# The first of two softmax weight operations of the last mixer, made by ScalarE in place of VectorE

## The edit

ScalarE gets a function c_first_weight(m), called right behind the exponentials of block m: it waits for the reciprocal (C_rd) and for the transposes of the block before (C_T), and writes m_w as a copy of m_p scaled by the first reciprocal. VectorE's operation that did this, with its wait, is taken out; its second operation waits for the same semaphore count as before.

```diff
+            def c_first_weight(m):
+
+                act.wait_ge(*after("C_rd", 2 * m))
+                if m:
+                    act.wait_ge(*after("C_T", m - 1))
+                A(m_w[:], m_p[:, 0, :], ACT.Copy, scale=c_rden[m % 2][:, 0:1]).then_inc(S["C_w"], 1)
+
...
                         if m < 16:
                             c_exps(m)
+                            c_first_weight(m)
...
                 V.reciprocal(rden, c_den[m % 2]).then_inc(S["C_rd"], 1)
                 dve.wait_ge(*after("C_rd", 2 * m))
                 V.tensor_scalar(rden[:, 1:2], rden[:, 1:2], small[:, 56:57], None, ALU.mult).then_inc(S["C_rd"], 1)
-                if m:
-                    dve.wait_ge(*after("C_T", m - 1))
-                V.tensor_scalar(m_w[:], m_p[:, 0, :], rden[:, 0:1], None, ALU.mult).then_inc(S["C_w"], 1)
                 dve.wait_ge(*after("C_w", 2 * m))
                 dve.wait_ge(*after("C_rd", 2 * m + 1))
                 V.scalar_tensor_tensor(out=m_w[:], in0=m_p[:, 1, :], scalar=rden[:, 1:2], in1=m_w[:],
```

## The program it belongs to

```python
def block(qblk):
    s = jnp.einsum('bqhmd,bkhmd->bhmqk', qblk, k, preferred_element_type=jnp.float32)
    p = jax.nn.softmax(s, axis=-1)
    w = p[:, :, 0] - lam * p[:, :, 1]
    return jnp.einsum('bhqk,bkhe->bqhe', w.astype(v.dtype), v)
```

## Baseline

| what | value |
|---|---|
| median of 3 executions | 2411.87 us (2411.75 to 2412.1) |
| the profiled execution's own time | 2412.52 us |
| its span | 2410.7 us, mean granted TensorE clock 0.995 |
| busy in the span: PE, DVE, ACT | 2348.6, 1458.4, 1055.3 us (97%, 60%, 44%) |
| 1866 to 1975 us, the 16 blocks: PE, DVE, ACT busy | 101.22, 90.82, 58.06 of 109.00 us, clock 0.97 |

### One profiled run, no edit

How to read it: one execution, slowest core, us unless ns; L and a number is a source line. 1 busy time by engine, 2 the same in 40 slices (tenths; PEclk the granted TensorE clock), 3 DMA queues, 4 the chain that set the end, 5 groups by cost and what they waited for, 6 DMA issues and landing times.

```text
span 2410.7 us, 30958 instructions
## 1 busy us (share of the span) xinstructions
PE 2348.6 (97%) x11342; PEld 1987.2 (82%) x11342; DVE 1458.4 (60%) x2073; ACT 1055.3 (44%) x1562; POOL 0.2 (0%) x4
## 2 busy tenths in 40 slices
PE   7899999999999999999999999999999989999999
PEld 5788888888888886888888878888866667888887
DVE  7777777757566677867556664433466875533333
ACT  5655555544223247854223333222347555332233
POOL 0000000000000000000000000000000000000000
PEclk9999999999999999999999999999999999999999
DMA  4222222224344531024444523323312112233231
GB/s 154 74 80 81 80 79 79 79 88 175 133 166 159 175 119 62 1 82 154 167 147 157 175 83 106 106 96 105 105 62 79 53 44 70 79 105 113 89 114 70
DMA packets 71246, 249.57 MB, mean 104 GB/s; under 512 B 9824, under 2 KB 10336, under 8 KB 70752
## 3 DMA queue, kind: packets, MB, share of 16 engines
q1 hardware_dynamic: 68912, 247.28, 29.5%
q10 hardware_dynamic: 2224, 0.79, 0.1%
HBM read 245.94 MB, written 2.10 MB: 103 GB/s over the span
## 4 chain that ended last, share of the span: by engine, by line
PE 88%; DVE 6%; ACT 3%; issue 2%; DMA 0%; ACTq 0%; SPq 0%; DVEq 0%
PE psum L438 26%; PE psum L439 26%; PE psum L440 26%; PE psum L502 2%; PE psum L856 1%; DVE w_lo L1697 1%; PE psum L555 1%; DVE nrm L1674 1%; PE psum L533 1%; PE psum L562 1%; PE psum L910 1%; PE psum L960 0%; DVE x L2211 0%; DVE h_lo L1667 0%; ACT w_hi L1040 0%
## 5 line engine op out<-in xcount | busy, mean ns | idle before, releaser
L438 PE MATMUL psum<-h_hi,w_hi 128*128 128x512 f32 x1768 | 684.4, 387 | 9.1 <-DVE w_lo L1697 4.5
L439 PE MATMUL psum<-h_lo,w_hi 128*128 128x512 f32 x1768 | 671.2, 380 | 0.0
L440 PE MATMUL psum<-h_hi,w_lo 128*128 128x512 f32 x1768 | 671.0, 380 | 0.0
L1040 ACT ACTIVATE w_hi<-raw 128x1024 fp32r<-128x1024 f32 x385 | 403.0, 1051 | 466.0 <-PE psum L440 456.5
L1697 DVE TENSOR_TENSOR w_lo<-raw,w_hi 128x1024 fp32r<-128x1024 f32 x385 | 466.5, 1221 | 139.6 <-ACT w_hi L1040 138.0
L438 PEld LDWEIGHTS psum<-h_hi,w_hi 128*128 128x128 f32 x1768 | 335.1, 190 | 69.3 <-issue 9.6
L440 PEld LDWEIGHTS psum<-h_hi,w_lo 128*128 128x128 f32 x1768 | 334.8, 189 | 47.8
L439 PEld LDWEIGHTS psum<-h_lo,w_hi 128*128 128x128 f32 x1768 | 335.1, 190 | 47.4 <-issue 2.6
L2189 DVE TENSOR_TENSOR s_s<-s_g,psum 128x512 f32<-128x512 f32 x44 | 37.1, 843 | 276.1 <-issue 218.7
L438 PE MATMUL psum<-f_hi,w_hi 128*128 128x512 f32 x512 | 194.0, 379 | 0.0
L439 PE MATMUL psum<-f_lo,w_hi 128*128 128x512 f32 x512 | 194.0, 379 | 0.0
(11 more groups left out here) (340 smaller groups left out, 3271.2 us busy)
## 6 DMA issues: line engine op xcount, KB each, us to landing
raw<-stream SPq DMA_DIRECT2D x385, 512.0 KB, 3.5
ada_raw<-ada_in SPq DMA_DIRECT2D x72, 512.0 KB, 4.1
x<-x_in SPq DMA_DIRECT2D x2, 1024.0 KB, 6.6
out<-x SPq DMA_DIRECT2D x8, 256.0 KB, 2.4
a_mask<-mask_in SPq DMA_DIRECT2D x1, 1024.0 KB, 9.9
crow<-crow_in SPq DMA_DIRECT2D x2, 512.0 KB, 5.1
gatew<-gate_in ACTq DMA_DIRECT2D x2, 256.0 KB, 3.5
a_cos<-rope_in SPq DMA_DIRECT2D x1, 256.0 KB, 7.8
```

The lines of the kernel that those rows point to most:

```text
L438: nc.tensor.matmul(o, whi, xh, start=start, stop=False)
L439: nc.tensor.matmul(o, whi, xl, start=False, stop=False)
L440: return nc.tensor.matmul(o, wlo, xh, start=False, stop=stop)
L1040: A(w_hi[:, slot(u0), :], raw[:, slot(u0), :], ACT.Copy).then_inc(S["hi"], 1)
```

## A guess before measuring

In parts of this stretch the softmax chain over VectorE and ScalarE, not TensorE's matmuls, was taken to set the end. Slides of 5.3 us plus 0.1 us for handovers made 5.4 us: 2417.3 us, range 2413.8 to 2420.3.

## On the chip

The edit hardly moved the run time (+0.39%).

The kernel with the change took 2422.78 us (median of 6 runs, 2421.26 to 2423.72) against 2412.13 us of the kernel before (6 runs, 2411.75 to 2414.43): 10.65 us more, a ratio of 1.0039 with a 95% interval of 1.0028 to 1.005. That is slower, as forecast, but outside the forecast range (2413.8 to 2420.3).

What follows compares the result with a forecast made beforehand.

Steps and rivals of the forecast that it cites:

- VectorE gains no free time: VectorE loses its first weight operation, 0.48 us, but its next operation needs the result at once, so little time is freed.
- The chain from the reciprocal to the second operation stays about 0.85 us, with a copy of 0.60 to 0.64 us: Reciprocal 0.17 us, ScalarE operation 0.60 to 0.64 and two handovers: again about 0.85 us, at most 0.05 us longer.
- The tail slides by about 0.9 us, and TensorE waits for it at five places, 5.3 us in all: ScalarE's work behind the exponentials slides; unabsorbed: 0.9 us third block, 0.7 and 1.2 at rotations, 0.9 fourteenth, 1.6 last two.
- 0.9 us in the fourteenth block: One of five places where nothing absorbs the slide of ScalarE's later work: about 0.9 us of the 5.3 us.
- In the other blocks TensorE's matmuls hide it.: Outside the five counted places, the slide of ScalarE's work behind the exponentials is hidden by TensorE's matmuls and costs nothing.

## Afterwards

### Why the prediction was right in direction and too small

The forecast was 2417.3 us, 5.4 us slower; measured were 10.65 us, outside its range. (Blocks are counted from 0.) The main cause of the 10.65 us is that ScalarE's own later work slides. In the traces ScalarE takes its operations in the program's order: o_hi, which needs nothing of the copy, started 0.10 us after the start of block 11's last accumulator read before the change, and 1.07 us after it with the copy ahead. Placed right behind the exponentials, the copy makes ScalarE wait until VectorE reaches the reciprocal (0.2 to 1.4 us a block) and then work 0.72 us. Everything behind it starts later: the evacuations, the squares, the logarithms of the norm, and the split whose w_hi VectorE needs, in some blocks, ahead of the next block's maximum. With this wait and a copy of that size on ScalarE, but a result that nobody reads and VectorE's two operations as before, the kernel was 7.85 us slower than before. The wait without a copy cost 3.46 us, a copy without the wait 4.48 us. The change in six blocks without such a tail cost 0.67 us, within noise.

Point by point:

- *VectorE gains no free time.* Right. Its second operation needs the copy at once. VectorE's 0.48 us operation became a wait of 0.54 us in each of 16 blocks, 8.6 us in all. That sum looks like the loss and is not: it stands where VectorE worked before.
- *The chain from the reciprocal to the second operation stays about 0.85 us, with a copy of 0.60 to 0.64 us.* Mis-sized: it is 0.92 to 0.96 us, against 0.81 to 0.85 before, and not at most 0.05 us longer, because the copy takes 0.721 us. The 0.64 us row that the estimate came from (o_hi) has no scale from a tile; the copy reads its scale from one. The Trainium skill's page "ScalarE: Activation LUTs", section "What ACT_TABLE_LOAD costs", gives about 93 ns more for each such per-partition operand; the trace agrees (0.721 us against 0.612 to 0.635 us for o_hi). It matters little: where this chain sets the end, it adds about 0.1 us a block.
- *The tail slides by about 0.9 us, and TensorE waits for it at five places, 5.3 us in all.* Right for these places. The loss is how much later a block's second weight operation starts in the trace after than in the trace before. It grew by 0.89 us between blocks 1 and 2, 1.04 between 3 and 4, 1.22 between 8 and 9, 0.95 between 11 and 12, and 1.65 between 13 and 15, 5.75 us together. (The prediction put 0.9 us in the fourteenth block, block 13; the traces have 0.12 us there and the 0.95 us one block earlier.) With the change in the six blocks 1, 3, 8, 11, 13 and 14 alone the kernel was 6.46 us slower; its trace lost 2.54 us behind block 8 instead of 1.22, with TensorE's clock at half, so not all of the 6.46 us need be slides.
- *"In the other blocks TensorE's matmuls hide it."* This is the step that failed: the prediction put the slides in all other blocks at nothing. Between blocks 6 and 7 the loss grew by 0.38 us, and behind blocks 7, 9 and 10 by 0.93, 0.90 and 0.97 us: 3.18 us. Behind the exponentials of 7, 9 and 10 stand ScalarE operations that TensorE itself waits for, a logarithm that frees a PSUM bank (blocks 7 and 10) and a square that is to be summed (block 9). They looked hidden because TensorE did not wait for them before; their slack, from ScalarE's end to TensorE's start, was 0.46 to 0.56 us, and they slid by 1.15 to 1.63 us. With the change in blocks 7, 9 and 10 alone the kernel was 2.35 us slower. The 0.38 us between blocks 6 and 7 stand in the trace of the unread copy too.

The slack could be read from the trace before. These are its rows of blocks 7, 9 and 10: the last accumulator read of block 7, then for each block the logarithm or square and the TensorE operation that needs it done:

```profile
1911.92 0.21 ACT L1545 ACTIVATION_READ_ACCUMULATOR m_p<-psum,small 128x1 f32 x1
1912.01 0.70 ACT L1068 ACTIVATE rst<-psum,cols 128x512 f32<-128x512 f32 x1
...
1913.17 0.60 PE L502 MATMUL psum<-ident,m_tmp 128*128 128x128 f32 x4
...
1925.47 0.60 ACT L1551 ACTIVATE sq<-psum 128x512 f32<-128x512 f32 x1
...
1926.63 1.02 PE L971 MATMUL psum<-sq,ones 128*128 128x512 f32 x2
...
1932.11 0.69 ACT L1068 ACTIVATE rst<-psum,cols 128x512 f32<-128x512 f32 x1
...
1933.27 1.02 PE L498 MATMUL psum<-m_tmp,rotm 128*128 128x512 f32 x2
```

Block 7's logarithm ended at 1912.71, and TensorE's transposes started at 1913.17: 0.46 us of slack, and no wait in the row. In blocks 9 and 10 it was 0.56 and 0.47 us. These are the rows of block 7 after the change:

```profile
1915.06 0.21 ACT L1545 ACTIVATION_READ_ACCUMULATOR m_p<-psum,small 128x1 f32 x1
1916.15 0.72 ACT L1553 ACTIVATE m_w<-m_p,small 128x512 f32<-128x512 f32 x1 [0.88 <-DVE small L2318]
1916.78 0.67 ACT L1068 ACTIVATE rst<-psum,cols 128x512 f32<-128x512 f32 x1
...
1917.59 0.63 PE L502 MATMUL psum<-ident,m_tmp 128*128 128x128 f32 x4 [1.12 <-ACT rst L1068]
```

The logarithm starts 1.72 us after the last accumulator read began, where it was 0.09: a slide of 1.63 us. TensorE waits 1.12 us.

The remaining 0.61 us between blocks 0 and 15 are the longer chain (0.11 and 0.12 us) and 0.38 us behind block 2, most of it one VectorE multiplication that waited 0.46 us for the one ahead of it. No other profiled kernel has this loss there (-0.08 to 0.03 us), also not the one with the unread copy and not the one with the change in block 2 among six; so it is not shown to come from the change, and why it came stays open. The three parts (5.75, 3.18 and 0.61) are, but for rounding, the 9.53 us by which the two traces part between blocks 0 and 15; 0.74 us lay ahead of the first changed instruction.

The kernel whose copy fed nobody lost 7.85 us and the change 10.65 us, but in the 16 blocks the two are closer. Between blocks 0 and 15 the trace of the unread copy lost 10.29 us, and 8.84 us without the 1.45 us that came with TensorE's clock at half behind block 8; the trace of the change lost 9.53 us. Of the 0.69 us between them, 0.22 are the longer chain and 0.46 the step behind block 2. So the slides of ScalarE's later work are some nine tenths of what was lost there.

What stays open is the rest of the gap between the two medians. As far as the traces show, it lies outside these blocks, where the profiled kernels differ anyway: they reach block 0's second weight operation between 0.65 us ahead of the kernel before and 0.84 us behind it, and take 441.19 to 442.45 us from block 15's to the end of the span. The kernel with the change in six blocks, 0 and 15 among them, has the 441.19, so that difference does not go with the copy. The two intervals (1.0019 to 1.0045 and 1.0028 to 1.005) overlap.

### What to carry to other kernels

An operation handed to a less busy engine is put into that engine's order, and if it waits there for the engine it came from, everything behind it waits too: VectorE was busy 90.82 of 109 us in this stretch and ScalarE 58.06, and the move still cost 10.65 us. The Trainium skill's page "Perfetto Trace Analysis", section "Optimizing Scalar/DVE Operations", says that with a saturated VectorE "offloading some work to Scalar (or even GPSIMD) may make sense"; this case shows what busy shares leave out. Before such a move, take each operation that would stand behind it, and set the slide not against the waits that the profile lists, but against the slack of operations that nobody waits for yet (0.46 to 0.56 us here, against slides of 1.15 to 1.63 us).

### What the runs showed of the hardware

TensorE's granted clock can fall behind such a wait, but it did not in every profiled kernel. At the rotation behind block 8, TensorE was idle 2.2 us in three of the profiled kernels. In the kernel after (window 1927 to 1931 us) the clock stayed at full, 2.4 GHz. It fell to half, 1.2 GHz, in the kernel with the change in blocks 1, 3, 8, 11, 13 and 14 alone, and in the one where ScalarE waits and makes a copy that nobody reads. Here are two stretches of that last one (us; busy us of PE, PEld, DVE, ACT, POOL; PEclk, DMA share, GB/s), right behind the wait:

```profile
1924.00:1926.00 2.00, 1.60 (x4) 0.60 (x6) 0.67 (x1) 1.29 (x2) 0.00 (x0) 0.93 0.00 0
1926.00:1928.00 2.00, 2.00 (x8) 0.74 (x5) 1.18 (x2) 0.00 (x0) 0.00 (x0) 0.50 0.11 25
```

The scores behind it took 1.87 us there, where they took 1.13 us in the kernel after, which had waited as long. These are their timeline rows, first of the kernel with the unread copy, then of the kernel after:

```profile
1925.46 1.87 PE L941 MATMUL psum<-m_qk 64*128 64x512 f32 x4
```

```profile
1926.62 1.13 PE L940 MATMUL psum<-m_qk 64*128 64x512 f32 x4
```

In that one execution of the kernel with the unread copy the loss between blocks 8 and 9 was 2.67 us instead of the 1.22 us of the kernel after. It is part of the spread of that kernel's times (2419.77 to 2422.25 us), and since the clock of the kernel after stayed at full there, not of the 9.53 us. Each of the three kernels was profiled once, so what decides whether the clock falls is not shown.
